# Latent attention: the maxima of a head's queries in two parts, each with its own row

**Trace summary.** The page is one execution under the profiler, slowest core; times in us unless marked ns, Lnnn a source line. Parts: engine busy times, 40 slices in busy tenths (PEclk is TensorE's granted clock), DMA queues, the critical chain, the costliest instruction groups (busy, mean ns, idle before and its releaser), DMA issues. The chain is left out here.

```text
span 3647.9 us, 66545 instructions
## 1 busy us (share of the span) xinstructions
PE 3398.0 (93%) x27254; PEld 2475.8 (68%) x27254; DVE 2221.8 (61%) x4121; ACT 1978.2 (54%) x3181; POOL 739.4 (20%) x439
## 2 busy tenths in 40 slices
PE   6899999988999899789986799999999999999899
PEld 3778887886888778667774555555555555555687
DVE  4544443236877655564434577777777777776444
ACT  4433333336777621344444677777777777777521
POOL 0000000010100000000015644444444444444200
PEclk8899999999999999899998999999999999999999
DMA  5453232227756154213346211111111122211243
GB/s 221 159 103 108 101 104 75 66 60 152 147 123 140 61 161 129 78 45 126 110 132 160 77 37 37 38 40 37 37 37 37 43 48 50 41 38 54 82 137 106
DMA packets 342551, 322.92 MB, mean 89 GB/s; under 512 B 212519, under 2 KB 292399, under 8 KB 334791
## 3 DMA queue, kind: packets, MB, share of 16 engines
q1 hardware_dynamic: 328256, 308.15, 30.7%
q10 hardware_dynamic: 13991, 10.52, 1.4%
HBM read 207.04 MB, written 118.18 MB: 89 GB/s over the span
## 5 line engine op out<-in xcount | busy, mean ns | idle before, releaser
L1897 PE MATMUL ml_scores<-ml_q,ml_k 97*128 97x512 f16 (+1 forms) x3168 | 794.8, 376 | 17.1 <-DMA ml_q<-ml_peak_rows 17.1
L2043 ACT ACTIVATE ml_p_hi<-ml_scores 128x1024 f16<-128x1024 f32 (+1 forms) x528 | 534.0, 1011 | 337.5 <-PE ml_scores L1897 318.0
L1874 POOL TENSOR_TENSOR ml_p_lo<-ml_p_f,ml_p_hi 128x1024 f16<-128x1024 f32 x256 | 546.0, 2133 | 755.7 <-ACT ml_p_f L2044 755.7
L2094 DVE TENSOR_REDUCE ml_peaks<-ml_aux 128x1 f32<-128x512 f32 x1024 | 661.7, 684 | 59.8 <-PE ml_aux L1897 50.0
L2044 ACT ACTIVATE ml_p_f<-ml_scores 128x1024 f32<-128x1024 f32 (+1 forms) x528 | 530.4, 1005 | 0.0
L2112 DVE TENSOR_TENSOR ml_p_lo<-ml_p_f,ml_p_hi 128x1024 f16<-128x1024 f32 (+1 forms) x272 | 343.4, 1263 | 231.9 <-ACT ml_p_f L2044 231.1
L1897 PEld LDWEIGHTS ml_scores<-ml_q,ml_k 97*128 97x128 f16 x3168 | 286.4, 98 | 282.3 <-issue 11.1
L1897 PE MATMUL ml_aux<-ml_k,ml_q 96*128 96x512 f16 (+1 forms) x1056 | 397.3, 381 | 51.2 <-DVE ml_peaks L2094 44.5
L647 DVE TENSOR_TENSOR pr_x_lo<-hT,pr_x_hi 128x512 fp32r<-128x512 f32 (+1 forms) x280 | 178.4, 638 | 356.0 <-ACT pr_x_hi L634 355.2
L1976 PE MATMUL ml_out_ps<-ml_v,ml_p_hi 128*128 128x65 f16 x4096 | 382.7, 193 | 2.7 <-DVE ml_mixed L2126 1.5
L1977 PE MATMUL ml_out_ps<-ml_v,ml_p_hi 128*128 128x64 f16 x4096 | 380.0, 191 | 0.0
(11 more groups left out here) (263 smaller groups left out, 6028.6 us busy)
## 6 DMA issues: line engine op xcount, KB each, us to landing
late_w<-in_ada_w SPq DMA_DIRECT2D x32, 512.0 KB, 3.9
pr_w_raw<-in_ev_w SPq DMA_DIRECT2D x6, 2048.0 KB, 8.6
o_raw<-mixT SPq DMA_DIRECT2D x18, 512.0 KB, 4.7
x<-o_x SPq DMA_DIRECT2D x18, 512.0 KB, 3.1
gate_rows<-gt_result SPq DMA_DIRECT2D x36, 256.0 KB, 2.8
v<-gt_heads SPq DMA_DIRECT2D x36, 256.0 KB, 2.0
ml_k<-k SPq DMA_DIRECT2D x16, 576.0 KB, 5.4
ml_v<-v SPq DMA_DIRECT2D x16, 576.0 KB, 5.5
```

The costliest lines, as they stand in the source:

```text
L1874: nc.gpsimd.tensor_tensor(p_lo[:, u % 3, 0:w], p_f[:, u % 2, 0:w], p_hi[:, u % 3, 0:w], ALU.subtract).then_inc(lo_pool, 1)
L1897: return nc.tensor.matmul(dst, lhsT, rhs, start=start, stop=stop)
L2043: nc.scalar.activation(p_hi[:, u % 3, 0:w], src[:, 0:w], ACT.Exp).then_inc(exp_done, 1)
L2094: nc.vector.reduce_max(peaks[:, 4 * t + c:4 * t + c + 1], src[:], AX.X).then_inc(peak_done, 1)
```

**Timings so far.**

| what | value |
|---|---|
| median of 3 runs | 3653.22 us (3649.03 to 3655.55) |
| span of the profiled execution | 3647.9 us |
| TensorE busy | 3398.0 us, 93% of the span |
| VectorE busy | 2221.8 us, 61% |
| ScalarE busy | 1978.2 us, 54% |
| GpSimd busy | 739.4 us, 20% |
| first and last row of maxima written | at 2054.6 and 3338.1 us |

**Computes.**

```python
def block(args):
    qn_b, qp_b = args
    s = (jnp.einsum('bqhd,bkhd->bhqk', qn_b, k_nope)
         + jnp.einsum('bqhd,bkd->bhqk', qp_b, k_pe)).astype(jnp.float32)
    p = jax.nn.softmax(s, axis=-1).astype(v.dtype)
    return jnp.einsum('bhqk,bkhd->bqhd', p, v)
```

**Modification.** The 65 products are cut into a first part of 33 (the prompt and query tiles 0 to 7) and a second of 32 (tiles 8 to 15). The first part, and four products of the second, stand in steps 16 to 32 of the head before; the other 28 stand in steps 0, 1 and 4 to 14 of the head itself. No maxima stand in steps 2, 3, 15, 19 and 30. Each part has its own negation, transpose and row, sent after step 30 of the head before and after step 15 of the head itself. Unit 17 waits for the second row. For head 0 only 37 products remain in the projection phase, and its first row is made at tile 48 (before: 57).

```diff
     PEAKS = [("pp", 0, 0)] + [("s", t, c) for t in range(NT_S) for c in range(SEQ_S // CH)]
     NPK = len(PEAKS)
+    CUT = 1 + NPK // 2
+    PART_ENDS = [CUT, NPK]
+    TILES_OF_PART = [[*range(8), NT_S, NT_S + 1], list(range(8, NT_S))]
+    spread = lambda steps: [(step, point) for step, n in steps for point in ((), (1,), (1, 3), (0, 1, 2))[n]]
+    AHEAD_POINTS = spread([(step, 0 if step == 19 else 2 + (step % 2 == 0 and step != 16 or step == 29)) for step in range(16, 30)])
+    EARLY_POINTS = spread([(31, 2), (32, 2)])
+    LATE_POINTS = spread([(0, 2), (1, 2)] + [(step, 3 if step in (6, 10) else 2) for step in range(4, 15)])
+    AHEAD = len(AHEAD_POINTS) + len(EARLY_POINTS)
+
+    PEAK_AT = {at: (1, i) for i, at in enumerate(AHEAD_POINTS + EARLY_POINTS)}
+    PEAK_AT.update({at: (0, AHEAD + i) for i, at in enumerate(LATE_POINTS)})
+
+    ROW_AT = {(AHEAD_POINTS[-1][0] + 1, 1): (1, 0), (LATE_POINTS[-1][0] + 1, 1): (0, 1)}
+    assert len(AHEAD_POINTS) == CUT and AHEAD + len(LATE_POINTS) == NPK
     PEAK_TILE = {}
-    for i in range(NPK):
-        PEAK_TILE.setdefault(12 + i * 44 // NPK, []).append(i)
-    ROW_TILE = 57
-    PEAK_POINTS = [(step, point) for step in range(6, NU) for point in ((0, 1, 2) if step % 2 == 0 else (1, 3) if step < 22 else (1, 2, 3))]
-    PEAK_POINTS = PEAK_POINTS[:NPK]
-    PEAK_AT = {at: i for i, at in enumerate(PEAK_POINTS)}
-    ROW_STEP = PEAK_POINTS[-1][0] + 1
+    for i in range(AHEAD):
+        PEAK_TILE.setdefault(13 + i * 40 // AHEAD, []).append(i)
+    ROW_TILE = 48
+
+    def placed(table, H, step, point):
+
+        dH, which = table.get((step, point), (HEADS, 0))
+        return (H + dH, which) if H + dH < HEADS else None
...
-        negpeak = sb("negpeak", [P, NT])
-        peak_rows = sb("peak_rows", [NT, P], FP16)
+        negpeak = [sb(f"negpeak{part}", [P, len(t)]) for part, t in enumerate(TILES_OF_PART)]
+        peak_rows = [sb(f"peak_rows{part}", [len(t), P], FP16) for part, t in enumerate(TILES_OF_PART)]
...
+        def wait_row(eng, H, part):
+
+            eng.wait_ge(row_in[part][H % 2], (H // 2 + 1) * 16 * (2 - part))
...
-            def rows(H):
+            def rows(H, part):
                 s = H % 2
-                sp.wait_ge(rows_read, H + 1)
-                sp.dma_start(q2[s][ROW:ROW + 1, 0, 0:SEQ_S], peak_rows[0:NT_S]).then_inc(row_in[s], 16)
-                sp.dma_start(q2[s][ROW:ROW + 1, 0, SEQ_S:TOK], peak_rows[NT_S:NT]).then_inc(row_in[s], 16)
+                sp.wait_ge(rows_read[part], H + 1)
+                if part == 0:
+                    sp.dma_start(q2[s][ROW:ROW + 1, 0, SEQ_S:TOK], peak_rows[0][8:10]).then_inc(row_in[0][s], 16)
+                    sp.dma_start(q2[s][ROW:ROW + 1, 0, 0:QW], peak_rows[0][0:8]).then_inc(row_in[0][s], 16)
+                else:
+                    sp.dma_start(q2[s][ROW:ROW + 1, 0, QW:SEQ_S], peak_rows[1][:]).then_inc(row_in[1][s], 16)
...
-                    rows(0)
+                    rows(0, 0)
...
+                rows(H, 1)
                 store(H, 1)
                 if H + 1 < HEADS:
-                    rows(H + 1)
+                    rows(H + 1, 0)
...
+                n = H * NPK + i
+                s, dst = H % 2, aux[n % 2]
                 if i == 0 and H:
                     pe.wait_ge(kq_in, 48 * H)
-                    pe.wait_ge(evacuated, (H - 1) * NG + 1)
-                if i >= 2:
-                    pe.wait_ge(peak_done, H * NPK + i - 1)
+                if n >= 2:
+                    pe.wait_ge(peak_done, n - 1)
+                if i == 1 and H:
+                    pe.wait_ge(rows_read[1], H)
+                if i == CUT + 1:
+                    pe.wait_ge(rows_read[0], H + 1)
+                if i == AHEAD + 4:
+                    pe.wait_ge(evacuated, H * NG + 1)
+                if H == 0 and i == 0:
+                    pe.wait_ge(first_k_in, 16)
+                    pe.wait_ge(k_rope, 2)
+                    pe.wait_ge(first_q_in[0], 32)
+                elif H == 0 and i % 16 == 1:
+                    x = i // 16 + 1
+                    pe.wait_ge(first_q_in[x % 2], 32 * (x // 2 + 1))
                 if kind == "pp":
                     for t in range(2):
                         last = mm(dst[:, t * SEQ_P:(t + 1) * SEQ_P], q2[s][0:MLA_K, 0, SEQ_S + t * P:SEQ_S + (t + 1) * P],
@@ -1912,10 +1950,11 @@
                     last = mm(dst[:], q2[s][0:MLA_K, 0, t * P:(t + 1) * P], k2[s][0:MLA_K, 0, c * CH:(c + 1) * CH], True, True)
                 last.then_inc(peak_mm, 1)
 
-            def peak_row(H):
-
-                pe.wait_ge(neg_done, H * 2 + 2)
-                nc.tensor.transpose(aux[1][0:NT, 0:P], negpeak[:], m.ident[:]).then_inc(row_mm, 1)
+            def peak_row(H, part):
+
+                bank = aux[(H * NPK + PART_ENDS[part] - 1) % 2]
+                pe.wait_ge(neg_done, H * 3 + 2 + part)
+                nc.tensor.transpose(bank[0:len(TILES_OF_PART[part]), 0:P], negpeak[part][:], m.ident[:]).then_inc(row_mm, 1)
...
-                        pe.wait_ge(row_in[s], H // 2 * 32 + 32)
+                        wait_row(pe, H, 0)
+                    if n == 1 + NKT:
+                        wait_row(pe, H, 1)
...
+                        pe.wait_ge(peak_done, H * NPK + AHEAD + 4)
...
-                        if H + 1 < HEADS and (step, point) in PEAK_AT:
-                            if PEAK_AT[step, point] == 0:
+                        at = placed(PEAK_AT, H, step, point)
+                        if at:
+                            if at == (1, 0):
                                 pe.wait_ge(kr_in[1], 16)
-                            peak(H + 1, PEAK_AT[step, point])
-                        if H + 1 < HEADS and (step, point) == (ROW_STEP, 3):
-                            peak_row(H + 1)
+                            peak(*at)
+                        row = placed(ROW_AT, H, step, point)
+                        if row:
+                            peak_row(*row)
...
+                if i + 1 in PART_ENDS:
+                    negate(H, PART_ENDS.index(i + 1))
+
+            def negate(H, part):
+                dve.wait_ge(peak_done, H * NPK + PART_ENDS[part])
+                nc.vector.tensor_reduce(negpeak[part][:, 0:8], peaks[:, part * 32:part * 32 + 32].rearrange("p (t c) -> p t c", c=4),
                                         AX.X, ALU.max, negate=True).then_inc(neg_done, 1)
-                nc.vector.tensor_scalar(negpeak[:, NT_S:NT], peaks[:, 4 * NT_S:4 * NT_S + 2], -1.0, None, ALU.mult)\
-                  .then_inc(neg_done, 1)
-                dve.wait_ge(row_mm, H + 1)
+                if part == 0:
+                    nc.vector.tensor_scalar(negpeak[0][:, 8:10], peaks[:, 4 * NT_S:4 * NT_S + 2], -1.0, None, ALU.mult)\
+                      .then_inc(neg_done, 1)
+
+            def peak_row(H, part):
+                src = aux[(H * NPK + PART_ENDS[part] - 1) % 2]
+                dve.wait_ge(row_mm, 2 * H + part + 1)
                 if H:
-                    dve.wait_ge(row_in[(H - 1) % 2], (H - 1) // 2 * 32 + 32)
-                nc.vector.tensor_scalar(peak_rows[:], aux[1][0:NT, 0:P], P_LOG, 1.0 / K_ROW, ALU.add, ALU.mult).then_inc(rows_read, 1)
+                    wait_row(dve, H - 1, part)
+                nc.vector.tensor_scalar(peak_rows[part][:], src[0:len(TILES_OF_PART[part]), 0:P], P_LOG, 1.0 / K_ROW, ALU.add, ALU.mult)\
+                  .then_inc(rows_read[part], 1)
```

More of the change, by code:

```diff
@@ L1664, in mla_stage @@
         to = lambda e: place[:, e // 3 % RING, e % 3]
-        names = ("kq_in first_k_in const k_rope peak_mm peak neg row_mm rows scores exp lo_pool lo_vec pv "
+        names = ("kq_in first_k_in const k_rope peak_mm peak neg row_mm scores exp lo_pool lo_vec pv "
                  "w_hi_done w_lo_done lat_hi_done lat_lo_done tile hi_plain raw_plain lo_even lo_odd across_in turned_dve turned_sum "
@@ L1668, in mla_stage @@
         S = {n: sem(n) for n in names.split()}
-        (kq_in, first_k_in, const_done, k_rope, peak_mm, peak_done, neg_done, row_mm, rows_read, scores_done, exp_done, lo_pool,
+        (kq_in, first_k_in, const_done, k_rope, peak_mm, peak_done, neg_done, row_mm, scores_done, exp_done, lo_pool,
          lo_vec, pv_done, w_hi_done, w_lo_done, lat_hi_done, lat_lo_done, tile_done, hi_plain, raw_plain, lo_even, lo_odd,
@@ L1672, in mla_stage @@
         pair_of = lambda n: [sem(f"{n}{i}") for i in range(2)]
-        w_in, wave_in, first_q_in, kr_in, row_in = [pair_of(n) for n in ("w_in", "wave_in", "first_q_in", "kr_in", "row_in")]
+        w_in, wave_in, first_q_in, kr_in = [pair_of(n) for n in ("w_in", "wave_in", "first_q_in", "kr_in")]
+        rows_read, *row_in = [pair_of(n) for n in ("rows_read", "row0_in", "row1_in")]
         v_in, gate_in = pair_of("v_in"), pair_of("gate_in")
@@ L1900, in peak @@
                 kind, t, c = PEAKS[i]
-                s, dst = H % 2, aux[i % 2]
+                n = H * NPK + i
+                s, dst = H % 2, aux[n % 2]
                 if i == 0 and H:
```

(33 more changed lines are left out.)

**Effect.** Change in run time: +0.45%.

The changed kernel takes 3666.99 us (median of 4 runs, 3665.37 to 3670.67), the kernel before 3652.69 us (4 runs, 3649.03 to 3655.55). The ratio is 1.0045, with a 95% interval of 1.0031 to 1.006: slower by 14 us, where 3623 us was forecast. The profiled execution's span went from 3647.9 to 3663.6 us.

The account below looks back on a forecast made before the run. The prediction took TensorE to set the attention loop's time, busy 83.14 of 86 us a head, with gains only in its idle gaps. Its terms, -15 - 15 - 5 - 8 + 7 + 6 = -30 us, gave 3623 us, range 3594 to 3649.

Parts of the forecast that it names:

- The gains named: Attention loop and projection phase: reductions 15 us, row of maxima 15, bare steps 5, first head's projection phase 8, all saved.
- Waits for the row of maxima: TensorE's attention-loop waits: rows sent earlier than their use, so about 15 of 17.1 us go.
- TensorE's waits for reductions: Attention loop: spreading the 65 products over nearly all 33 steps removes about 15 of 23.6 us.
- the odd steps of three maxima: Odd steps with a residual cost VectorE 3.1 us against TensorE's 2.6; four a head shrink to one.
- the first row: First head's row, sent many tiles earlier; its one wait is 8.0 of the 17.1 us.
- the lighter projection phase: First head's projection phase sheds 28 products: perhaps 8 us saved.
- the bare steps around a head's end are partly filled: about 5 us: Steps around a head's end, TensorE busy 14.36 of 16 us: filling them partly saves about 5 us.
- The term for a second negation: Each head: second wait for negated maxima, 0.8 us at worst, partly hidden; with sixteen more transposes, about 6 us added.
- The last head: Last head gains the 28 products shed by the first head's projection phase: 7 us added.
- The way to the slower side: Second row, steps 15 to 17: about 2 us wait plus full second negation wait, 45 us over 16 heads, about 3664 us.
- The sign: Whole kernel: faster by over 0.2% at 0.80, within 0.2% at 0.13, slower at 0.07.

**Why the prediction was wrong.**

The main cause of the slower time is a collision of VectorE with GpSimd that the new order brought about. At each head's end four products for maxima now stand in the head's steps 0 and 1, and VectorE reduces them ahead of the write-out of the previous head's finished sums. So VectorE's small scaling of 8 reciprocals, 0.23 us when free, starts just behind the start of a GpSimd residual of 2.13 us and stands still until that ends (2.05 us). The next scaling, of 2 numbers, meets GpSimd's gating (1.21 us; held in the kernel before too, 1.50 us), VectorE's own residual meets another of GpSimd's (2.98 us in place of 1.23), and TensorE waits for it. Step 3 of a head took 5.35 us, before 2.31. In eight heads TensorE's granted clock then fell to the lower of its two levels (1.2 GHz) for a part of steps 4 and 5, at 1.6 us a head, some 13 us in all. With the scaling folded into an instruction that reads PSUM, at the same place in the order, the time fell from 3667.0 to 3609.2 us; with the four products moved and all instructions kept, to 3620.0 us; in neither did the clock fall in heads 1 to 15. A second collision, at the negation of the prompt's maxima (1.72 us, before 0.16), cost some 16 us more: with both cured the kernel took 3592.4 us, 1.6% under the kernel before.

The Trainium skill, on its page "SBUF — State Buffer", section "Who interferes with whom", says that VectorE and GpSimd share a pair of ports to SBUF, held for a whole instruction, by which a `tensor_scalar` between SBUF operands and a `tensor_tensor` with two SBUF inputs can be shut out, and a `tensor_reduce` never is. The traces of this case agree: 2.05 and 2.98 us for the first two beside 0.23 and 1.23 us free, and 0.19 us for a reduction while GpSimd ran. That it is the ports which are held no run here shows; the traces show the waiting and when it ends.

- **The gains named were real.** Waits for the row of maxima, 17.1 us, went to nothing. TensorE's waits for reductions fell by 11.8 us, where about 15 were forecast, and the odd steps of three maxima, forecast to shrink as VectorE had 3.1 us of work in them, fell from 3.33 to 2.68 us (three a head). The loop began 21.1 us earlier, where 16 us were forecast, 8 for the first row and 8 for the lighter projection phase. With both collisions cured the kernel was 58 us under the kernel before, about twice the 30 us forecast: the terms for the gains were, if anything, too small.
- **The step that failed: "the bare steps around a head's end are partly filled: about 5 us".** It took those steps as room to spare, from TensorE's share in a window. VectorE's order around them was not followed: what the products for maxima would push back, and onto what. Steps 31, 32 and 0 to 5 around the 15 head ends took 332.0 us together, before 269.7, so 62 us were lost in place of 5 us gained, the falls of the clock included. And even without collisions the room was not free: steps 0 and 1 went from 2.03 to 2.47 us, 0.22 us for each product, near the 0.24 us of each of six score products in 1.46 us, and with both collisions cured these stretches still took 276.4 us, 6.7 us more than before.
- **The term for a second negation: 0.8 us a head at worst, some 6 us with the transposes.** The second negation was nearly free (step 15 takes 2.13 us with it, where a step without maxima took 2.03). It was the first one, moved to step 30, whose length rose from 0.16 to 1.72 us; the forecast took its duration as fixed. TensorE's wait for negated maxima went from 13.1 to 16.4 us in all, so the size was not far off, but for another reason than the one given, and with the negation written as a reduction the wait fell to 0.9 us.
- **The last head** was forecast 7 us longer for its 28 products, and was 7.5 us longer. That is in part luck: 3.0 us of it are the collision in its step 3, and with both collisions cured the last head was 4.0 us longer than before.
- **The way to the slower side was a wrong one.** It had each head wait about 2 us for its second row, ending at 3664 us (its own terms come to some 3662). No wait for a row is among the loop's waits after. That its time is close to the measured one is chance.
- **The sign could have been doubted from the trace of the kernel before.** The scaling of 8 numbers there took 0.23 us, and that of 2 numbers 1.50 us. In that order hardly anything waited behind the delay: TensorE waited 1.5 us in all for the write-out, and folding the scaling away changed the time by a ratio of 0.9992 (0.9982 to 1.0001).

**What to carry to other kernels.**

When work is moved on VectorE, look at what stands right behind it in VectorE's own order, and lay its new time beside GpSimd's instructions: here a small product from SBUF to SBUF that started inside a GpSimd instruction took as long as what was left of it. A small instruction that takes several times as long as a larger one of its kind was the mark of such a meeting, even where it cost nothing yet. Doing the scaling in the instruction that reads PSUM, or writing a sign change as a reduction, took the instruction out of the way, so a reordering that looks like a loss may be a gain with one small instruction rewritten.

**What the runs showed of the hardware.**

- The delay depends on the kind of instruction: 2 numbers a partition took 1.72 us as a product and 0.145 us as a reduction, on the same data at the same place, with GpSimd's residual running in both. Its length is what was left of the GpSimd instruction and not a matter of size: 2.05 us for 8 numbers, 1.72 us for 2, each ending about 0.03 us behind GpSimd.
- It also goes the other way. GpSimd's gating of 128 x 128, 0.45 us in the run with the scaling folded, took 1.44 us in the changed kernel, from 2750.44 to 2751.88, while VectorE's residual ran until 2751.56.
- Instructions with one input in PSUM and one in SBUF weren't held: with the scaling folded in the write-out took 0.75 us, though it started 0.1 us behind a GpSimd residual of 2.13 us, and the changed kernel's smaller one took 0.29 us from 2748.38, with GpSimd at work since 2748.36.
